# First modulation loaded and multiplied in two halves by features, with the first halves of three projection blocks between them

## The chip, the cores and the metric

The kernel runs on one core of a Trainium2 chip. The metric is the time of one execution on the device in microseconds (us). PE is TensorE, ACT is ScalarE, DVE is VectorE, POOL is GpSimd, SP is SyncE; here SP issues the loads of weights and POOL the small loads.

## The reference, cut to what is needed here

Two transformer blocks over 256 tokens of 1024 features. The change touches only the beginning of the first: the modulation vector `mod` from `c`, the normed and modulated tokens `h`, and the projection `h @ w_in`.

```python
mod = (jax.nn.silu(c) @ w_ada + b_ada).reshape(b, N_MOD, 1, d)     # N_MOD = 6, d = 1024
shift1, scale1, gate1, shift2, scale2, gate2 = (mod[:, i] for i in range(N_MOD))
h = rms_norm(x, norm1_g) * (1 + scale1) + shift1
proj = h @ w_in                                                    # 1024 x 3078
cb, cc, cu, sq, sk, sv, fq, fk, fv, flog = jnp.split(proj, cuts, axis=-1)
...                                                                # attentions, convolution, w_out
h2 = rms_norm(x, norm2_g) * (1 + scale2) + shift2
return x + gate2 * moe_ffn(h2, ...)                                # 32 experts, top 4
```

The second block (an FFT mixer, a pooling mixer, two dense feed-forwards) follows.

## The kernel before, in words

Everything is float32; products that need the precision are made of three matmuls in a rounded format (`mm3`, lines 542 to 544: high times high, high times low, low times high), so weights and activations are split into a rounded high part and the low remainder. For weights ACT makes the high part (`hi`, line 2425) and DVE the low one (`lo`, line 1547), a piece of two 128-row chunks at a time, into five pairs of buffers.

All large weights go through a ring of 16 slots of 1 MB; SP issues the loads in one fixed list and waits, for each, until the slot's former content has been used. At first eight slots are in turn.

The beginning runs so. `w_ada` has 6144 columns. The first 2048 (`shift1`, `scale1`) are loaded as eight units of 128 rows (`ada(0, k)`, 8 KB in a row), the tokens `x` between the second and the third. PE multiplies each unit with the turned `silu(c)` as it lands (`ada_unit`, line 562), the rows of the result lying on four groups of partitions. After the eighth, DVE adds the bias (`mod_done`, line 1551), PE turns the row into columns with four transposes (line 596), and DVE makes the factors `a1` = gain times (1 + scale) and `s1` = shift per feature (lines 1586 and 1589). Meanwhile PE has transposed the normed tokens (`h turned`, line 570). Then ACT and DVE apply `a1` and `s1` to all eight feature chunks (`hT`, lines 2445 and 1594), ACT rounds (`hTH`, line 2455), DVE takes the remainder (`hTL`, line 1606), and PE begins to project.

`project` works through eight blocks of 384 columns (`b`), each in four pieces (`kp`, two feature chunks) for two halves of the tokens (`t`), 12 matmuls to a piece, into three PSUM banks in turn: a bank is taken again when its block has been copied out (`land`). Between the pieces stand the eight units of the next 2048 columns (`ada(1, k)`), the turning of heads (`head_turn`), the cumulated gates (`cumulate`, `turn_cum`) and the logits (`sb_z`), in an order written out by hand for every engine. The attentions, the output projection, the routing and then 32 experts follow; SP loads the experts' weights (`in_w_mlp`, 400 MB) ahead into the ring as slots come free.

Of the kernel before, what the change touches and what calls it, by code (L numbers as in the profile page):

```python
# [7 lines left out]
F32 = mybir.dt.float32  # L8
# [27 lines left out]
IN_WIDE = [384, 384, 390, 384, 384, 384, 384, 384]  # L36
HEADS = [range(4), range(4, 6)]
AB = (0, 2, 1, 3)
# [86 lines left out]
def front_order():  # L125

    order = []
    for n in range(16):
        order.append(("in", n // 2, n % 2))
        if 2 <= n < 10:  # L130
            order.append(("ada", 1, n - 2))
    return order


def ring_order():

    order = [("ada", 0, k) for k in range(8)] + front_order()
# [19 lines left out]
    for n, name in enumerate(order):  # L157
# [9 lines left out]
        uses[s] += 3 if name[0] == "in" and name[1] >= 6 else 1  # L167
# [12 lines left out]
def build(nc, I, out, counts, counting):  # L180
    with ExitStack() as ctx:
# [108 lines left out]
        hT = v1(o_hT, 2048).rearrange("p (k t) -> p k t", k=8)  # L290
# [12 lines left out]
        T2k = v1(o_ws + 2048, 2048).rearrange("p (t n) -> p t n", t=2)  # L303
        o_cT = al(256)
# [23 lines left out]
        mview = PS[:, 3, :].rearrange("p (c q z) -> p q c z", c=4, q=4)  # L328
# [12 lines left out]
        def in_psum(b, t):  # L341
            v = PS[:, (2 * b + t) % 3, 0:384]
            return v if b < 6 else v.rearrange("p (s c) -> p s c", s=3)
# [145 lines left out]
        def piece(st, n):  # L489

            if st == "in":
                name, bufs = ("in", n // 4, n % 4 // 2), in_bufs
# [24 lines left out]
        def emptied(name):  # L517

            kind = name[0]
            if kind in ("in", "out", "abc", "abr", "gate", "up", "down"):  # L520
                st, n = {
                    "in": lambda: ("in", 4 * name[1] + 2 * name[2] + 1),
# [32 lines left out]
        def _(pe):  # L555
# [21 lines left out]
            for k in range(4):  # L577
                ada_unit(0, k, 2)
            pe.wait_ge(*done("xn 1"))
            for m in range(4):  # L580
                turn(lambda i, k: xn[:, i, k * 128:(k + 1) * 128], m, 4 + m, "h turned")
            for k in (4, 5, 6):
                ada_unit(0, k, 2)
# [4 lines left out]
            for k in range(8):  # L588
                pe.transpose(PS[:, 1, 64 + k * NROW:64 + (k + 1) * NROW], strided(A[0:NROW, o_rows:o_rows + 1024], k),
                             CT(C_IE + 128, NROW, 0, NROW))  # L590
            pe.wait_ge(s_load["gq"], 128)
            pe.transpose(PS[:, 0, 128:132], gqrow, CT(C_IE + 192, 4, 64, 68)).then_inc(*P.tick("rows turned"))
            ada_unit(0, 7, 2)
            pe.wait_ge(*done("mod 0"))
            for cc in range(4):
                t = pe.transpose(PS[:, 3, cc * 128:(cc + 1) * 128], modr[:, 0, cc * 128:(cc + 1) * 128], ident)
            t.then_inc(*P.tick("mod turned"))

            P = sig["pe_front"]
            pe.wait_ge(s_load["cw"], 16)  # L600
            pe.wait_ge(s_load["fb"], 16)
            for w in range(2):
                pe.matmul(PS[:, 2, w * 256:w * 256 + 256], sel(0, 3, w, 128), cwr, start=True, stop=True)
            pe.wait_ge(*done("s1"))
            pe.matmul(PS[:, 3, 0:256], sel(0, 3, 2, 128), cwr, start=True, stop=True)
            pe.matmul(PS[:, 3, 256:262], sel(0, 1, 0, 128), fbrow, start=True, stop=True).then_inc(*P.tick("cw spread"))

            def project(*pieces):
                for n in pieces:
                    b, kp, w = n // 4, n % 4, IN_WIDE[n // 4]  # L610
                    _, hi, lo, _, _ = piece("in", n)
                    pe.wait_ge(*done(("in", "lo", n)))
                    if n == 4:
                        pe.wait_ge(*done("cwb"))
                    if b == 0:
                        pe.wait_ge(*done(("hTL", kp)))
                    for t in range(2):
                        if kp == 0 and 2 * b + t >= 3:
                            pe.wait_ge(*done(("land", (2 * b + t - 3) // 2, (2 * b + t - 3) % 2)))
# [15 lines left out]
            def turn_cum():  # L635
                pe.wait_ge(*done("cum kept"))
                for i in range(2):
                    t = pe.transpose(PS[0:6, 7, 256 + i * 128:384 + i * 128], cum[:, i, :], ident)
# [2604 lines left out]
```

## Time and profile before

| | us |
|---|---|
| median of 3 timed executions | 1640.74 |
| lowest, highest | 1639.66, 1645.13 |
| span of the profiled execution, first to last instruction | 1637.1 |
| median less that span | 3.6 |

The profiled execution's time is known by its span; what a timed execution has around it is put at the difference of 3.6 us. In the rows below, starts count from the span's start. The granted clock is 1.00 for TensorE's 2.4 GHz and 0.50 for 1.2 GHz. "DMA share" is the busy share of the 16 DMA engines, which can read a little over 1. A timeline's row may merge several equal instructions (x8). A matmul of full float32 counts as two records, so a unit of four matmuls shows as x8.

### The profile page before, as it was taken

To read this page: it belongs to the slowest core of one execution; us is meant where nothing else is said; L and a number is where in the kernel's file an instruction comes from. 1 tells how busy PE (TensorE), PEld (TensorE's weight loads), DVE (VectorE), ACT (ScalarE), POOL (GpSimd) and SP (SyncE) were. 2 spreads that over 40 slices of the span, in tenths; PEclk is the share of its full clock that TensorE was granted. 3 is DMA by queue.
4 is the path that set the end of the run, shared out by engine and by line. 5 is a ranking of instruction groups with operands and counts; after the bars stand their busy time and mean duration, and the time that the engine had idled before them with its cause. 6 is when DMAs were issued, how large, how long until landed. Compare 5 with 4: busy or idle time off the path is not lost. (4 is left out here: it accounts for less than half of the span.)

```text
span 1637.1 us, 21486 instructions
## 1 busy us (share of the span) xinstructions
PE 1527.4 (93%) x8573; PEld 868.8 (53%) x8573; DVE 667.5 (41%) x960; ACT 454.2 (28%) x754; POOL 99.7 (6%) x114
## 2 busy tenths in 40 slices
PE   6999899999999998999998889887999999999998
PEld 3888633333333333333333323222858998789986
DVE  3576623233222222322222222223866565465654
ACT  3474411101111110111110101002765444354443
POOL 3032000000000000000000000000530002200000
PEclk8999899999999999999999999999999999999999
DMA  9977789999999999999999999999636555466530
GB/s 366 336 222 270 311 331 428 426 425 410 427 425 426 425 426 427 427 425 426 426 427 426 427 425 426 427 427 345 211 103 219 184 192 190 129 207 191 181 103 26
DMA packets 109695, 534.24 MB, mean 326 GB/s; under 512 B 6769, under 2 KB 69896, under 8 KB 83040
## 3 DMA queue, kind: packets, MB, share of 16 engines
q1 hardware_dynamic: 107600, 529.97, 81.7%
q8 instruction: 120, 1.97, 0.5%
q0 software_dynamic: 1936, 1.98, 0.4%
q14 instruction: 39, 0.32, 0.1%
HBM read 530.87 MB, written 1.05 MB: 325 GB/s over the span
## 5 line engine op out<-in xcount | busy, mean ns | idle before, releaser
L937 PE MATMUL ps<-ring,arena 128*64 128x512 f32 x2040 | 490.5, 605 | 21.6 <-DMA ring<-in_w_mlp 19.9
L937 PEld LDWEIGHTS ps<-ring,arena 128*64 128x64 f32 x2040 | 131.4, 137 | 260.0 <-issue 210.0
L955 PE MATMUL ps<-ring,arena 128*64 128x512 f32 x1024 | 229.1, 594 | 16.3 <-DMA ring<-in_w_mlp 9.3
L1547 DVE TENSOR_TENSOR wl<-ring,wh 128x1024 fp32r<-128x1024 f32 x132 | 162.1, 1232 | 134.1 <-ACT wh L2425 134.1
L542 PE MATMUL ps<-hth,wh 128*128 128x256 f32 x704 | 199.8, 284 | 1.5 <-DVE htl L2216 1.4
L543 PE MATMUL ps<-htl,wh 128*128 128x256 f32 x704 | 197.4, 280 | 0.0
L544 PE MATMUL ps<-hth,wl 128*128 128x256 f32 x704 | 196.8, 280 | 0.0
L2016 DVE TENSOR_TENSOR arena<-ps,arena 128x1024 f32<-128x1024 f32 x68 | 83.3, 1224 | 255.6 <-PE ps L962 248.8
L2425 ACT ACTIVATE wh<-ring 128x1024 fp32r<-128x1024 f32 x132 | 139.3, 1060 | 147.1 <-PE ps L544 147.1
L955 PEld LDWEIGHTS ps<-ring,arena 128*64 128x64 f32 x1024 | 74.9, 137 | 163.3 <-issue 140.0
L2041 DVE TENSOR_TENSOR arena<-ps,arena 128x512 f32<-128x512 f32 x34 | 23.5, 692 | 332.4 <-PE ps L955 329.3
L543 PEld LDWEIGHTS ps<-htl,wh 128*128 128x128 f32 x704 | 134.4, 191 | 0.0
L542 PEld LDWEIGHTS ps<-hth,wh 128*128 128x128 f32 x704 | 132.2, 188 | 2.3 <-DVE htl L2216 1.2
L544 PEld LDWEIGHTS ps<-hth,wl 128*128 128x128 f32 x704 | 133.3, 189 | 0.0
L2689 ACT ACTIVATE arena<-arena 128x512 f32<-128x512 f32 (+1 forms) x33 | 20.4, 617 | 307.4 <-DVE arena L2029 307.4
L2710 ACT ACTIVATE obh<-arena 128x512 fp32r<-128x512 f32 x30 | 18.9, 630 | 288.6 <-DVE arena L2041 288.6
L542 PE MATMUL ps<-wh,fth 128*128 128x512 f32 x176 | 69.7, 396 | 0.0
L543 PE MATMUL ps<-wl,fth 128*128 128x512 f32 x176 | 69.5, 395 | 0.0
L544 PE MATMUL ps<-wh,ftl 128*128 128x512 f32 x176 | 69.4, 394 | 0.0
L2670 ACT ACTIVATE arena<-ps,arena 128x256 f32<-128x256 f32 x60 | 30.6, 561 | 123.0 <-PE ps L908 115.7
L3079 POOL MEMSET arena<- 128x1144 f32 x1 | 1.1, 1059 | 990.9 <-DVE htl L2216 990.9
L542 PE MATMUL ps<-wp,ht 128*128 128x384 f32 (+1 forms) x128 | 45.9, 359 | 1.5 <-DVE wp L1547 1.4
(442 smaller groups left out, 1835.4 us busy)
## 6 DMA issues: line engine op xcount, KB each, us to landing
ring<-in_w_mlp SPq DMA_DIRECT2D x190, 2048.0 KB, 27.7
ring<-in_w_ada SPq DMA_DIRECT2D x24, 1024.0 KB, 10.7
ring<-in_ffn_w_gate SPq DMA_DIRECT2D x22, 1024.0 KB, 5.5
ring<-in_ffn_w_up SPq DMA_DIRECT2D x22, 1024.0 KB, 5.4
ring<-in_ffn_w_down SPq DMA_DIRECT2D x22, 1024.0 KB, 4.9
ring<-in_w_in SPq DMA_DIRECT2D x10, 768.0 KB, 11.9
ring<-in_w_in_ab SPq DMA_DIRECT2D x6, 1024.0 KB, 11.6
ring<-in_w_out SPq DMA_DIRECT2D x4, 1024.0 KB, 5.1
```

The costliest lines, as they stand in the source:

```text
L542: pe.matmul(o, lh, rh, start=first, stop=False)
L543: pe.matmul(o, lh, rl, start=False, stop=False)
L544: return pe.matmul(o, ll, rh, start=False, stop=last)
L937: t = pe.matmul(PS[64 * g:64 * g + 64, HB[hb][ns], :], x[:, k8, :], u[:, f:f + 512], start=False, stop=k8 == 7)
L955: t = pe.matmul(PS[64 * g:64 * g + 64, 3, :], a4[:, kc, 64 * kg:64 * kg + 64], u[:, c, g * 512:(g + 1) * 512], start=k8 == 0, stop=k8 == 7)
L1547: dve.tensor_tensor(l, src, h.bitcast(F32), ALU.subtract).then_inc(*V.tick((st, "lo", n)))
L2016: dve.tensor_tensor(x, PS[:, b:b + 2, :], x, ALU.add).then_inc(*tick(name))
L2041: dve.tensor_tensor(OBF, PS[:, bank, :], G2R, ALU.mult).then_inc(*tick(n_f))
L2425: act.activation(h, src, ACT.Copy).then_inc(*S.tick((st, "hi", n)))
L2670: act.activation(XGT[b % 2][:, k, :], PS[:, bank, (k % 2) * 256:(k % 2) * 256 + 256], ACT.Identity, scale=a2[:, k:k + 1], bias=sh2[:, k:k ...
L2689: act.activation(SIG[:, 0:n], GLU[:, 0:n], ACT.Sigmoid, scale=1.702).then_inc(*Q.tick(name))
L2710: act.activation(OBH[0], OBF, ACT.Copy).then_inc(*SM.same())
```

## The change

The 2048 columns of the first modulation are cut by features: `modA` is `shift1` and `scale1` of features 0 to 511, `modB` of 512 to 1023. Each half is four units of 256 rows by 1024 columns, a unit in two loads of 128 rows, in which a row gives two runs of 512 columns (2 KB). `x` is loaded before them. After `modA` PE projects the pieces of features 0 to 511 of blocks 0, 1 and 2 (six pieces, in six banks, since each block stays open), with the units of `modB` between them; then the second halves. `a1`, `s1`, `hTH` and `hTL` are made by halves and by chunk, ACT rounding straight from the turned tokens (`xT`, now copied out of PSUM) with the factors applied. The eight units of the second modulation move later. Small things move along: a first square root on ACT ahead of the tokens, biases of the modulation in another order on POOL, the cumulated gates into bank 6.

```diff
+IN_BANKS = [(0, 1), (4, 5), (2, 6), (0, 1), (2, 0), (1, 2), (0, 1), (2, 0)]
+PIECES = [(b, kp) for kps in ((0, 1), (2, 3)) for b in range(3) for kp in kps]
+PIECES += [(b, kp) for b in range(3, 8) for kp in range(4)]
...
 def front_order():
 
-    order = []
-    for n in range(16):
-        order.append(("in", n // 2, n % 2))
-        if 2 <= n < 10:
-            order.append(("ada", 1, n - 2))
-    return order
+    order = [("modA", k) for k in range(4)] + [("in", 0, 0), ("in", 1, 0), ("modB", 0), ("modB", 1), ("in", 2, 0)]
+    order += [("modB", 2), ("modB", 3), ("in", 0, 1), ("in", 1, 1)]
+    units = [(2, 1)] + [(b, hf) for b in range(3, 8) for hf in range(2)]
+    for n, mods in enumerate(((0,), (1,), (2, 3), (4, 5), (6, 7))):
+        order += [("ada", 1, k) for k in mods] + [("in", *units[n])]
+    return order + [("in", *u) for u in units[5:]]
...
+            def mod_unit(part, k, bank):
+                u = rows_of((part, k), 2)
+                pe.wait_ge(*landed((part, k)))
+                for q in range(2):
+                    for c in range(2):
+                        p = 64 * q + 32 * c
+                        t = pe.matmul(PS[p:p + 32, bank, :], cTp[:, 2 * k + c, :], u[:, c, q * 512:(q + 1) * 512],
+                                      start=k == 0, stop=k == 3)
+                t.then_inc(*P.tick((part, k)))
+
+            def mod_turned(h):
+                b, v = MODS[h]
+                o = 3 * h, 16 - 16 * h
+                pe.wait_ge(*done(f"mod {'AB'[h]}"))
+                for cc in range(4):
+                    t = pe.matmul(PS[:, o[0], o[1] + 2 * cc:o[1] + 2 * cc + 2], modr[:, b, cc * 128:(cc + 1) * 128],
+                                  S_[:, :, 0].bitcast(F32), start=True, stop=True)
...
-            project(0, 1, 2, 3)
-            ada_unit(1, 0, 6)
-            project(4, 5)
-            ada_unit(1, 1, 6)
...
+            project(0, 1)
+            pe.wait_ge(*done("cwb"))
+            mod_unit("modB", 0, 3)
+            project(2, 3)
+            for k in (1, 2, 3):
+                mod_unit("modB", k, 3)
+            project(4)
+            mod_turned(1)
+            project(5, 6, 7, 8, 9)
+            pe.wait_ge(*done("fB"))
+            ada_unit(1, 0, 7)
             project(10, 11)
...
+            h_part(0, 1)
             h_low(0)
+            los(0)
             h_low(1)
...
+            h_part(2, 3)
+            h_low(2, 3)
+            los(1, 2)
+            los(3, 4, 5)
+            mod_done("B", 3)
+            los(6)
+            a1s1(1)
+            h_part(4, 5)
+            h_low(4, 5)
+            los(7)
+            h_part(6, 7)
+            h_low(6, 7)
+            los(8, 9)
...
+            h_high(0, 1)
+            his(1)
+            h_high(2, 3)
             his(2)
...
             taps()
-            his(5)
+            his(3, 4, 5, 6, 7)
+            h_high(4, 5, 6, 7)
+            his(8, 9)
...
+            def mod_half(part, k):
+                for c in range(2):
+                    rows = I["w_ada"][0][256 * k + 128 * c:256 * k + 128 * c + 128, 0:2048]
+                    fill((part, k), lambda u: u[:, 1024 * c:1024 * c + 1024].rearrange("p (q n) -> p q n", q=2),
+                         rows.rearrange("p (q h n) -> p h q n", q=2, h=2)[:, "AB".index(part[-1]), :, :])
```

On SP, from the first loads on, this stood before (`w_ada` 128x2048 is a unit of a modulation, `w_in` 128x4x384 half a block, the second `const` a table of 512 KB):

```order
L3112 DMA ring<-in_w_ada 128x2048 x2
L3119 DMA arena<-in_x 128x2x1024
L3112 DMA ring<-in_w_ada 128x2048 x6
L3112 DMA ring<-in_w_in 128x4x384 x2
L3119 DMA arena<-in_const 128x1024
L3112 DMA ring<-in_w_in 128x4x384
L3112 DMA ring<-in_w_ada 128x2048
```

And this stands there now (128x2x512 is half a unit of `modA` or `modB`):

```order
L3176 DMA arena<-in_x 128x2x1024
L3169 DMA ring<-in_w_ada 128x2x512 x8
L3169 DMA ring<-in_w_in 128x4x384 x2
L3169 DMA ring<-in_w_ada 128x2x512 x4
L3169 DMA ring<-in_w_in 128x4x390
L3169 DMA ring<-in_w_ada 128x2x512 x4
L3169 DMA ring<-in_w_in 128x4x384
L3176 DMA arena<-in_const 128x1024
```

Ahead of the first half block of `w_in` now stand `x` and four units of `w_ada`, where `x` and eight stood; the other four come in twos behind half blocks.

On PE, from the first unit of the modulation to the first projection matmul (L542), this stood before (L570 is the transposing of the tokens, L586 to L592 that of small rows, L596 the turn of the modulation, L603 to L606 the spreading of the convolution's taps):

```order
L562 MATMUL ps<-ring,arena 32x512 x16
L570 MATMUL ps<-arena 128x128 x16
L562 MATMUL ps<-ring,arena 32x512 x12
L586 MATMUL ps<-arena 128x7 x8
L589 MATMUL ps<-arena 128x7 x8
L592 MATMUL ps<-arena 128x4
L562 MATMUL ps<-ring,arena 32x512 x4
L596 MATMUL ps<-arena 128x128 x4
L603 MATMUL ps<-arena 128x256 x2
L605 MATMUL ps<-arena 128x256
L606 MATMUL ps<-arena 128x6
L542 MATMUL ps<-wp_51,ht_49 128x384
```

And this stands there now, from the second of the two turns of small rows (L595 is a unit of `modA`, L581 the tokens, L604 the turn of the modulation, L553 the first projection matmul):

```order
L614 MATMUL ps<-arena 128x7 x8
L595 MATMUL ps<-ring,arena 32x512 x4
L581 MATMUL ps<-arena 128x128 x16
L595 MATMUL ps<-ring,arena 32x512 x4
L623 MATMUL ps<-arena 128x4
L595 MATMUL ps<-ring,arena 32x512 x4
L627 MATMUL ps<-arena 128x256
L604 MATMUL ps<-s,arena 128x2 x4
L630 MATMUL ps<-arena 128x256
L632 MATMUL ps<-arena 128x256
L633 MATMUL ps<-arena 128x6
L553 MATMUL ps<-wp_51,ht_49 128x384
```

Four units stand ahead of the first projection matmul where eight stood, and the turn is four matmuls of two columns instead of four transposes.

On DVE, from the bias of the first modulation on, this stood before (L1551 adds the bias, L1547 is a weight's low part, L1586 and L1589 are `a1` and `s1`, L1594 `hT`, L1606 `hTL`):

```order
L1551 TENSOR_TENSOR arena<-ps,arena 128x512
L1547 TENSOR_TENSOR wp_52<-ring,wp_51 128x768
L1586 SCALAR_TENSOR_TENSOR arena<-ps,arena 128x8
L1589 COPY arena<-ps 128x8
L1594 TENSOR_SCALAR arena<-ps,arena 128x256 x4
L1606 TENSOR_TENSOR ht_50<-arena,ht_49 128x512 x2
L1547 TENSOR_TENSOR wp_54<-ring,wp_53 128x768
```

And this stands there now (L1599 the bias of the first half, L1604 and L1606 `a1` and `s1`, L1612 `hT`, L1619 `hTL` of one chunk, L1593 a weight's low part):

```order
L1599 TENSOR_TENSOR arena<-ps,arena 128x512
L1604 SCALAR_TENSOR_TENSOR arena<-ps,arena 128x4
L1606 COPY arena<-ps 128x4
L1612 TENSOR_SCALAR arena<-arena 128x256 x2
L1619 TENSOR_TENSOR ht_50<-arena,ht_49 128x256
L1593 TENSOR_TENSOR wp_52<-ring,wp_51 128x768
L1619 TENSOR_TENSOR ht_50<-arena,ht_49 128x256
L1612 TENSOR_SCALAR arena<-arena 128x256 x2
L1619 TENSOR_TENSOR ht_50<-arena,ht_49 128x256 x2
L1593 TENSOR_TENSOR wp_54<-ring,wp_53 128x768
```

The first weight's low part now stands behind the factors and the first chunk's remainder, and all chunks of features 0 to 511 stand ahead of the second weight's low part.

## Rows read from the trace of the kernel before

**Rows 1.** The page: the span, then the DMA rate over 40 slices.
```profile
span 1637.1 us, 21486 instructions
GB/s 366 336 222 270 311 331 428 426 425 410 427 425 426 425 426 427 427 425 426 426 427 426 427 425 426 427 427 345 211 103 219 184 192 190 129 207 191 181 103 26
```

**Rows 2.** The page's groups: expert matmuls (count, busy, mean ns, idle before and its releaser).
```profile
L937 PE MATMUL ps<-ring,arena 128*64 128x512 f32 x2040 | 490.5, 605 | 21.6 <-DMA ring<-in_w_mlp 19.9
```

**Rows 3.** Stretches around the first expert: PE's busy us, clock, DMA share, GB/s.
```profile
196.00:200.00 4.00, 3.85 (x20) 0.54 0.03 12
212.00:216.00 4.00, 4.00 (x22) 1.00 0.95 389
```

**Rows 4.** Stretches: busy us (instructions) by engine, PE's granted clock, DMA share, GB/s.
```profile
0.00:36.00 36.00, 21.39 (x110) 9.09 (x110) 10.38 (x28) 9.74 (x17) 15.48 (x35) 0.90 0.95 363
36.00:60.00 24.00, 24.00 (x133) 20.75 (x133) 12.82 (x17) 11.62 (x17) 2.85 (x3) 0.93 1.03 400
60.00:90.00 30.00, 30.00 (x205) 25.95 (x204) 17.55 (x32) 19.87 (x28) 6.11 (x12) 1.00 0.93 260
400.00:1000.00 600.00, 562.61 (x2788) 197.99 (x2786) 157.39 (x212) 65.27 (x128) 0.00 (x0) 0.99 1.01 426
```

**Rows 5.** PE's timeline, 5 to 40 us: start, us, line, form, count, [idle before, releaser].
```profile
6.93 1.93 PE L562 MATMUL ps<-ring,arena 128*32 128x512 f32 x8 [2.99 <-DMA ring<-in_w_ada]
9.96 1.93 PE L562 MATMUL ps<-ring,arena 128*32 128x512 f32 x8 [1.10 <-DMA ring<-in_w_ada]
18.35 1.94 PE L562 MATMUL ps<-ring,arena 128*32 128x512 f32 x8 [1.00 <-DMA ring<-in_w_ada]
26.45 1.06 PE L562 MATMUL ps<-ring,arena 128*32 128x512 f32 x8 [1.41 <-DMA ring<-in_w_ada]
29.06 1.94 PE L562 MATMUL ps<-ring,arena 128*32 128x512 f32 x8
36.02 0.67 PE L542 MATMUL ps<-wp,ht 128*128 128x384 f32 x1
38.73 0.52 PE L544 MATMUL ps<-wp,ht 128*128 128x384 f32 x1
39.51 0.34 PE L544 MATMUL ps<-wp,ht 128*128 128x384 f32 x1
```

**Rows 6.** Timeline of ACT and VectorE, from the tokens' arrival to the weights' split.
```profile
12.94 1.06 ACT L2431 ACTIVATE arena<-arena 128x1024 f32<-128x1024 f32 x1 [10.28 <-DMA arena<-in_x]
31.13 0.69 DVE L1551 TENSOR_TENSOR arena<-ps,arena 128x512 f32<-128x512 f32 x1 [1.47 <-PE ps L562]
33.38 1.90 DVE L1594 TENSOR_SCALAR arena<-ps,arena 128x256 f32<-128x256 f32 x4
35.19 0.68 DVE L1606 TENSOR_TENSOR ht<-arena,ht 128x512 fp32r<-128x512 f32 x1
37.11 0.95 DVE L1547 TENSOR_TENSOR wp<-ring,wp 128x768 fp32r<-128x768 f32 x1
```

**Rows 7.** Timeline of POOL, 0 to 37 us: the issue of the taps' load.
```profile
12.04 0.51 POOL L2992 DMA_DIRECT2D arena<-in_conv_w  x1
```

**Rows 8.** Timeline at 185 us: the same kind of small turn through S.
```profile
185.29 0.99 PE L846 MATMUL ps<-s,arena 128*128 128x2 f32 x8
```

**Rows 9.** PE's timeline, 44 to 104 us: units of the second modulation (L562).
```profile
46.08 1.07 PE L562 MATMUL ps<-ring,arena 128*32 128x512 f32 x8
51.45 1.06 PE L562 MATMUL ps<-ring,arena 128*32 128x512 f32 x8
62.34 1.07 PE L562 MATMUL ps<-ring,arena 128*32 128x512 f32 x8
71.25 3.64 PE L562 MATMUL ps<-ring,arena 128*32 128x512 f32 x32
```

**Rows 10.** SyncE's stretches: PE's granted clock, DMA share, GB/s.
```profile
80.00:90.00 10.00, 1.00 1.08 206
29.00:33.00 4.00, 0.51 1.05 350
```

More of the change, by code:

```diff
@@ L166, in ring_order @@
         at += 1
-        uses[s] += 3 if name[0] == "in" and name[1] >= 6 else 1
+        uses[s] += {"modA": 2, "modB": 2, "in": 3 if name[0] == "in" and name[1] >= 6 else 1}.get(name[0], 1)
         before = [prior[s]]
@@ L576, in _ @@
             pe.wait_ge(*done("cT"))
[L577 to L583, printed above, removed]
+            def mod_unit(part, k, bank):
[14 more added lines that the diff above has]
+                                  S_[:, :, 0].bitcast(F32), start=True, stop=True)
+                t.then_inc(*P.tick(f"mod {'AB'[h]} turned"))
+            mod_unit("modA", 0, 2)
             pe.wait_ge(s_load["rows"], 16 * NROW)
@@ L597, in _ @@
-            t.then_inc(*P.tick("mod turned"))
-            P = sig["pe_front"]
+                t = pe.transpose(PS[:, 1, 64 + k * NROW:64 + (k + 1) * NROW], strided(A[0:NROW, o_rows:o_rows + 1024], k),
+                                 CT(C_IE + 128, NROW, 0, NROW))
+            t.then_inc(*P.tick("rows turned"))
+            mod_unit("modA", 1, 2)
+            pe.wait_ge(*done("xn 1"))
+            for m in range(4):
+                turn(lambda i, k: xn[:, i, k * 128:(k + 1) * 128], m, 4 + m, "h turned")
@@ L600, in _ @@
+            mod_unit("modA", 2, 2)
+            pe.wait_ge(s_load["gq"], 128)
+            pe.transpose(PS[:, 0, 128:132], gqrow, CT(C_IE + 192, 4, 64, 68)).then_inc(*P.tick("gq turned"))
+            mod_unit("modA", 3, 2)
             pe.wait_ge(s_load["cw"], 16)
             pe.wait_ge(s_load["fb"], 16)
[L602 to L605, printed above, removed]
@@ L606, in _ @@
-            pe.matmul(PS[:, 3, 256:262], sel(0, 1, 0, 128), fbrow, start=True, stop=True).then_inc(*P.tick("cw spread"))
+            pe.matmul(PS[:, 3, 0:256], sel(0, 3, 0, 128), cwr, start=True, stop=True)
+            pe.wait_ge(*done("S"))
+            mod_turned(0)
+            pe.matmul(PS[:, 3, 256:512], sel(0, 3, 1, 128), cwr, start=True, stop=True)
+            pe.wait_ge(*done(("xT", 3)))
+            pe.matmul(PS[:, 7, 0:256], sel(0, 3, 2, 128), cwr, start=True, stop=True)
+            pe.matmul(PS[:, 7, 256:262], sel(0, 1, 0, 128), fbrow, start=True, stop=True).then_inc(*P.tick("cw spread"))
@@ L621, in project @@
                             k = 2 * kp + c
[L622 removed]
+                            if b == 0 and t == 0:
+                                pe.wait_ge(*done(("hTL", k)))
+                            i = mm3(pe, PS[:, IN_BANKS[b][t], 0:w], hTH[:, k, t * 128:(t + 1) * 128],
                                     hTL[:, k, t * 128:(t + 1) * 128], hi[:, c, :], lo[:, c, :], k == 0, k == 7)
@@ L642, in head_turn @@
                 pe.wait_ge(*done(("headed", kind)))
-                pe.wait_ge(*done(("sb add", 0) if kind else "fB"))
+                if kind:
+                    pe.wait_ge(*done(("sb add", 0)))
+                else:
+                    pe.wait_ge(*done("a1 B"))
+                    for t in range(2):
+                        pe.wait_ge(*done(("land", 1, t)))
                 for m in range(3):
@@ L3008, in _ @@
             small("cw", cwr, I["conv_w"][0, :, :])
+            for q in range(4):
+                small("ab", modr[32 * q:32 * q + 1, 1, :], I["b_ada"][:, 2048 + 512 * q:2560 + 512 * q])
             small("rb", rbrow, I["router_b"])
```

243 lines of the change are left out of this document (116 added, 127 removed).

## The prediction

> **What bounds the kernel now.** Start with the page's 40 slices: the long middle of the program runs at 425 to 428 GB/s without a break [rows 1]. Those are the experts' weights, and the groups say that PE waits there for DMA [rows 2]. So the end of the program follows from the moment at which that stream runs without a stop. The short stretches around the first expert show when: from 196 to 200 us DMA is idle (share 0.03), the ring being full, and at 212 it is back at 0.95 [rows 3]. It restarts when PE begins to use the first expert's weights, and since loading had stopped before, whatever brings PE there earlier brings everything behind it forward by as much.
>
> What brings PE there? From 36 to 90 us it is busy all the time, from 0 to 36 only 21.4 us of 36 [rows 4]. PE's timeline shows that beginning: the units of the modulation follow their loads (idle, released by DMA), the eighth starts at 29.06, and the first projection matmul at 36.02 [rows 5]. So the front is: wait for 9 MB, then a chain of small steps, then PE without a gap. Every microsecond by which gapless work starts earlier counts, less the work that is put back into it.
>
> **When the first half of the modulation is there.** The first, second and fourth unit start at 6.93, 9.96 and 18.35, released by their loads; `x` arrived between, at 12.94 [rows 5, 6]. From 9.96 to 26.45 six loads of 1 MB arrived, 2.75 us each, 381 GB/s. The new list has `x` and then four units, five times 1 MB again, so the fourth unit of `modA` lands at about 18.35. A unit takes PE 1.93 us at 1.2 GHz and 1.06 us at 2.4 GHz [rows 5]. PE has by then turned rows and tokens: `x` arrives at about 6.93 instead of 12.94, and normed tokens, small rows and third unit fit before 18.35. The unit ends between 19.4 and 20.3. The biases could be late: the four loads of them that come last on POOL are issued behind the taps, so at about 12, where now the taps are [rows 7]; they have over 7 us until they are needed. I take 20.2, near the later end, since 2 KB runs replace 8 KB runs.
>
> **From there to the first projection matmul.** Adding the bias 0.69 and two hand-overs 0.19 (31.13 less the end of the unit at 31.00, and as much again) [rows 5, 6]. The turn through `S` does not stand there now; the same kind took 0.99 us at full clock [rows 8], and up to twice that at half clock: 1.45 taken. `a1` and `s1` 0.27. So the factors stand at 22.8. On DVE follow two chunks of `hT` (half of 1.90: 0.95), one `hTL` (0.38, half of 0.68 with its fixed part), and the low part of the first weight (0.95), with hand-overs 2.35 us [rows 6]. ACT makes `hTH` beside it. PE begins at 25.15 instead of 36.02: **10.9 us earlier**.
>
> **What is put back.** Four units of `modB` now lie between projections: 1.06 for the first, then 0.91 each (four in 3.64) [rows 9], 3.8 us. The second turn: 1.0. The taps' spreading stays ahead of the projections. A wait of about 0.3 for chunks 4 to 7: after the turn PE has piece 5 (2.15 us, two pieces and a unit being 5.37) [rows 9], in which DVE must make `a1`, `s1`, two `hT` and two `hTL`, 2.0 us. The half clock lasts to about 39 now, 3 us into the projections [rows 5]; I assume as much after the new start, so no difference. Sum: 10.9 - 3.8 - 1.0 - 0.3 = **5.8 us**. In places of the trace: the pieces that now end with the fourth unit of the second modulation at 63.4 [rows 9] would end at about 57.5.
>
> Work that costs nothing here: copying the tokens out of PSUM (2 copies each on ACT and DVE, 0.6 us each) lies in the wait for `modA`; the root ahead of the tokens moves a table load under the load of `x`. ACT and DVE are busy 11.6 and 12.8 of 24 us beside the projections [rows 4]; the rounding moved in there does not fill them. The six banks let blocks 0 to 2 stay open; block 3 takes the banks of block 0, copied out 4 pieces (8.6 us) earlier.
>
> **Does DMA keep up?** At 381 GB/s the third and fourth unit of `modB` land at 32.9 and 35.6 (behind `modA`: three half blocks of 0.8 MB and four units). PE, by the sum, comes to the fourth at 38.3: 2.7 us to spare. The last unit of the second modulation ends 25.5 MB of the list, at 71; PE comes to that pair at 75. So the lead, ample now, shrinks to 3 or 4 us.
>
> One rule on runs: the row of 80 to 90 us, in which the columns of the last two blocks are read in runs of 512 bytes, shows 206 GB/s at a full DMA share; the row from 29 to 33, with runs of 1.5 KB, 350 [rows 10]. The Trainium skill ("DMA: Bandwidth & Descriptors", Specifications) says transfers reach line rate from 512 bytes on. By that rule the 2 KB runs would cost nothing and the sum would stay at 5.8 us; by the 350 of the row it would be the first rival below. The trace does not agree with the rule at 512 bytes.
>
> **The rivals.**
>
> *DMA's lead is used up.* If the 25.5 MB come at 350 GB/s, `modA` lands 1.2 us later and the last pair of the second modulation at 77, some 1 us after PE: the gain is 5.8 - 1.2 - 0.8 = 3.8 us, and with gaps from slots freed late 1 to 4: 1637 to 1640. For it: the row of 350, and the short lead. Against: 400 GB/s from 36 to 60, where both kinds of load are mixed [rows 4].
>
> *The clock falls more.* PE is idle or lightly loaded between `modA` and the projections. Now a like stretch puts it at half clock from 29 to 39 [rows 5]. If the low clock covers the turn, two pieces and the first unit of `modB` as well, that is 0.5 + 1.7 + 0.9 = 3.1 us: gain 2.7, 1638.0. The Trainium skill ("TensorE: Matmul & The Clock Gate", HAM oscillation) tells of this: waits for DMA between bursts let every burst begin cold. By that rule this rival's 1638.0 would be the time; the trace agrees so far as the half clock before 39 us shows.
>
> *Short runs make it slower.* If the 2 KB runs came at the 206 GB/s of 512-byte runs, four units would take 20.3 us instead of 11.0; `modA` 9.3 us later, `modB` 18.7, and PE would wait 6.7 us more at its fourth unit: 16 lost against 5.8, 1651. It turns at 4.2 us lost per half, 275 GB/s. For it: that row; against: 350 at 1.5 KB.
>
> **How the numbers follow.** Forecast (PE without a gap from 25 us, gain 4 to 8): 0.62. DMA's lead 0.20. Clock 0.10. Short runs 0.06, other losses on that side 0.02. The profiled execution would have a span of 1637.1 - 5.8 = 1631.3; with the 3.6 us around it, which is also how it stands to the median before, 1634.9. A measurement of this kernel tells about 0.3% (4.9 us) from no change: the forecast's gain is over it in some five sixths of its share, 0.52 in all; the rest of it with the two middle rivals, 0.40; slower 0.08. The range: 8 us of gain (the unit at 19.4, no loss of clock) to almost none, 1632 to 1640.5.
>
> **What would show it.** First projection matmul at 25.2 (24 to 27); the fourth unit of `modA` at 18.4; PE without waits for `ring` loads from 28 to 80 us (else the first rival); half clock ending by 29 (else the second); 2 KB loads at 370 GB/s or more (else the third); the first expert some 6 us earlier, with DMA idle before it as now. It is wrong if PE gets its lead at 57 us and the first expert does not keep it, which would mean that a chain other than PE's sets the front.

## The result, and the profile after

The kernel after takes 1639.05 us (median of 20 executions, 1632.82 to 1644.41), the kernel before, run beside it, 1642.77 (20, 1639.13 to 1646.84): ratio 0.998, interval 0.9971 to 0.9988, a gain of 3.7 us by the medians and 2.0 to 4.8 by the interval, where 5.8 were forecast. Two more groups of runs gave 1639.17 against 1642.36 and 1639.09 against 1642.45. The profiled execution of after has the lowest time of its 20, so its span is no measure of the change, and that it lies beside the 1631.3 of the forecast is luck; places inside it can be compared.

The page of after (span, DMA rate, the queue that brings program code, the experts' matmuls; [rows 1, 2]):

```profile
span 1631.0 us, 21560 instructions
...
GB/s 351 380 218 280 289 392 426 426 409 409 428 425 426 426 427 426 427 426 426 425 425 426 426 425 428 426 426 347 200 103 224 193 190 181 130 215 186 181 104 27
...
q8 instruction: 121, 1.98, 0.5%
...
L983 PE MATMUL ps<-ring,arena 128*64 128x512 f32 x2040 | 487.8, 603 | 22.6 <-DMA ring<-in_w_mlp 20.5
```

The middle still runs at 425 to 428 GB/s; what bounds it is the same. PE's timeline of the beginning of after, answering to [rows 5, 9] (start, us, line, form, count, idle before and its releaser):

```profile
10.39 1.94 PE L595 MATMUL ps<-ring,arena 128*32 128x512 f32 x8 [6.38 <-DMA ring<-in_w_ada]
12.26 1.02 PE L611 MATMUL ps<-arena 7*128 7x7 f32 x8
13.13 1.08 PE L614 MATMUL ps<-arena 7*128 7x7 f32 x8
14.14 1.94 PE L595 MATMUL ps<-ring,arena 128*32 128x512 f32 x8
16.00 3.68 PE L581 MATMUL ps<-arena 128*128 128x128 f32 x16
19.61 1.09 PE L595 MATMUL ps<-ring,arena 128*32 128x512 f32 x8
20.78 1.06 PE L595 MATMUL ps<-ring,arena 128*32 128x512 f32 x8
22.82 1.02 PE L604 MATMUL ps<-s,arena 128*128 128x2 f32 x8 [0.35 <-DVE arena L1599]
26.30 0.49 PE L553 MATMUL ps<-wp,ht 128*128 128x384 f32 x1 [1.27 <-DVE wp L1593]
29.46 0.52 PE L554 MATMUL ps<-wp,ht 128*128 128x384 f32 x1
30.05 0.34 PE L553 MATMUL ps<-wp,ht 128*128 128x384 f32 x1
37.62 2.78 PE L595 MATMUL ps<-ring,arena 128*32 128x512 f32 x24
54.54 1.06 PE L573 MATMUL ps<-ring,arena 128*32 128x512 f32 x8
```

The first projection matmul is at 26.30 instead of 36.02. Units of `modB` and of the second modulation show no wait for `ring`. From 10.39 to 20.78 PE hardly waits for DMA: the third and fourth unit of `modA` (19.61 and 20.78) stand there without idle time. PE itself is late, since units, small turns and tokens run at 1.2 GHz (1.94, 1.02, 1.08, 3.68 us). The loads are late too, but less: the second half of the fourth unit landed at 19.45, where 18.35 was forecast. Beside it ACT and DVE, as in [rows 6]:

```profile
6.93 1.06 ACT L2492 ACTIVATE arena<-arena 128x1024 f32<-128x1024 f32 x1 [2.96 <-DMA arena<-in_x]
...
23.96 0.16 DVE L1604 SCALAR_TENSOR_TENSOR arena<-ps,arena 128x4 f32<-128x4 f32 x1 [1.28 <-PE ps L604]
...
25.29 0.95 DVE L1593 TENSOR_TENSOR wp<-ring,wp 128x768 fp32r<-128x768 f32 x1
```

DVE waits 1.28 us for the turn and only then makes the weight's low part, for which PE waits 1.27 us. The stretches of after ([rows 3, 4]: engines' busy us, then clock, DMA share, GB/s):

```profile
0.00:36.00 36.00, 24.23 (x130) 17.13 (x131) 16.30 (x38) 14.46 (x25) 16.64 (x34) 0.95 0.98 345
36.00:60.00 24.00, 23.81 (x146) 19.92 (x144) 14.15 (x24) 11.12 (x17) 4.03 (x7) 1.00 1.04 402
60.00:90.00 30.00, 30.00 (x208) 24.09 (x208) 16.45 (x30) 21.79 (x30) 7.19 (x14) 1.00 1.07 319
400.00:1000.00 600.00, 562.20 (x2817) 195.84 (x2817) 154.90 (x209) 65.34 (x128) 0.00 (x0) 1.00 1.01 426
190.00:194.00 4.00, 3.87 (x23) 3.17 (x23) 3.73 (x12) 0.00 (x0) 0.00 (x0) 0.57 0.24 102
```

Ahead of the first expert DMA is idle again: at a share of 0.24 from 190 to 194 us, at 0.00 from 192 to 196. What came of the lead by then is best followed at fixed operations. "Gate row" is the first spreading of the gate vector behind the attentions (L781 before, L827 after), "first" and "last" are the first and last matmul of an expert's first product (L937, L983).

| profiled kernel | first projection | full clock from | gate row | first | last | first to last |
|---|---|---|---|---|---|---|
| before | 36.0 | 39.3 | 165.1 | 204.9 | 1123.8 | 918.9 |
| before, again (e5) | 35.5 | 40.4 | 165.3 | 203.7 | 1123.2 | 919.4 |
| after | 26.3 | 30.0 | 160.8 | 197.0 | 1118.3 | 921.3 |
| after, again (e1) | 26.0 | 29.5 | 160.4 | 199.3 | 1120.5 | 921.2 |
| after, again (e13) | 26.0 | 29.9 | 160.5 | 196.8 | 1120.6 | 923.8 |

The lead is 4.6 us at the gate row, by the means. Then the experts of after take 1.8 to 4.9 us longer, though nothing of them was changed. A stop of PE in the second expert has that size. PE of after there, and the queue that brings program code in the 0.1 us from 250.8:

```profile
249.73 1.03 PE L1001 MATMUL ps<-ring,arena 128*64 128x512 f32 x4
253.40 1.08 PE L1001 MATMUL ps<-ring,arena 128*64 128x512 f32 x4 [2.64 <-issue]
```

```profile
q8 instruction: 1, 0.02, 65.4%
```

In a series of 16 equal matmuls PE stands still for 2.64 us after the second, and waits for nothing that the profile shows ("issue"). It stops at 250.76; one packet of code passes between 250.8 and 250.9; PE goes on at 253.40. In before, a packet passed between 259.0 and 259.1, while PE was working:

```profile
257.57 4.96 PE L955 MATMUL ps<-ring,arena 128*64 128x512 f32 x21
```

The same is seen at every such stop. From 190 to 1140 us the 17 profiles of this case have 81 stops of over 1 us that the profile puts down to "issue" or to PE's own sequencer ("PEq"). Ahead of every restart the last code packet had begun 2.3 to 3.1 us earlier (median 2.8), while in that stretch such packets come only every 11 us on average.

### The profile page after: what moved, and what is told of

It is laid out like the page before. It is cut to its first block and busy times, and to the rows that moved or that the text cites. A ratio compares the mean times of both kernels' runs of the same rounds, so it can differ in the third digit from the quotient of the medians.

```text
span 1631.0 us, 21560 instructions
## 1 busy us (share of the span) xinstructions
PE 1520.5 (93%) x8585; PEld 862.8 (53%) x8585; DVE 671.2 (41%) x973; ACT 455.8 (28%) x759; POOL 102.1 (6%) x117
## 3 DMA queue, kind: packets, MB, share of 16 engines
q8 instruction: 121, 1.98, 0.5%
q0 software_dynamic: 2000, 1.98, 0.4%
## 5 line engine op out<-in xcount | busy, mean ns | idle before, releaser
L983 PE MATMUL ps<-ring,arena 128*64 128x512 f32 x2040 | 487.8, 603 | 22.6 <-DMA ring<-in_w_mlp 20.5
L983 PEld LDWEIGHTS ps<-ring,arena 128*64 128x64 f32 x2040 | 129.5, 136 | 261.2 <-issue 212.1
L1593 DVE TENSOR_TENSOR wl<-ring,wh 128x1024 fp32r<-128x1024 f32 x132 | 162.1, 1232 | 133.6 <-ACT wh L2484 133.5
L553 PE MATMUL ps<-hth,wh 128*128 128x256 f32 x704 | 199.6, 284 | 1.9 <-DVE htl L2275 1.9
L1001 PEld LDWEIGHTS ps<-ring,arena 128*64 128x64 f32 x1024 | 73.0, 137 | 168.2 <-issue 138.8
L553 PEld LDWEIGHTS ps<-hth,wh 128*128 128x128 f32 x704 | 132.1, 188 | 2.6 <-DVE htl L2275 1.5
L553 PE MATMUL ps<-wh,fth 128*128 128x512 f32 x176 | 69.8, 396 | 0.0
L553 PE MATMUL ps<-wp,ht 128*128 128x384 f32 (+1 forms) x128 | 46.1, 360 | 2.9 <-DVE wp L1593 2.7
```

What stands on the lines that cost most here:

```text
L553: pe.matmul(o, lh, rh, start=first, stop=False)
L983: t = pe.matmul(PS[64 * g:64 * g + 64, HB[hb][ns], :], x[:, k8, :], u[:, f:f + 512], start=False, stop=k8 == 7)
L1001: t = pe.matmul(PS[64 * g:64 * g + 64, 3, :], a4[:, kc, 64 * kg:64 * kg + 64], u[:, c, g * 512:(g + 1) * 512], start=k8 == 0, stop=k8 == 7)
L1593: dve.tensor_tensor(l, src, h.bitcast(F32), ALU.subtract).then_inc(*V.tick((st, "lo", n)))
```

## The experiments

**e1: after, unaltered.**

> The changed kernel once more, unaltered. Theory (the front gives 4.3 us and all of it reaches the end; the 6.1 us between the two profiled spans contain chance): the output projection's first gate row (L827, at 160.81 in the first profile, 165.05 before) starts again within 0.4 us of 160.8, while the first expert's matmul (L983, 197.00 then) may lie 1 to 4 us later; time 3 to 5 us under the kernel before, ratio 0.997 to 0.998. Rival (a wait inside the experts takes part of the gain): the gain at L827 stays 4.3 but the time is only 1 to 3 us lower, and the stretch from the first to the last expert matmul is longer by the rest.

Measured 1639.17 (12 runs), 0.9979 (0.9967 to 0.9991). The gain is real and about 3 us; the profiled span of 1631.0 is not reproduced (1634.0). The gate row stood at 160.4, and the stretch from the first to the last expert matmul was 921.2 us, again 2.3 longer than in the profile of before: the sign of the rival.

**e2: the weight's low part ahead of the factors on DVE.**

```diff
+            lo("in", 0)
...
             a1s1(0)
...
-            los(0)
```

> The low part of the first weight made before the factors, in VectorE's idle 1.28 us behind the first bias. Theory (the first projection waits for VectorE, 1.27 us on that low part): first projection matmul at 25.4 instead of 26.30, L827's counterpart 0.5 to 0.9 us earlier, time about 0.5 to 0.9 us lower. Rival (PE is bound by something behind it, the loads): first matmul earlier, L827's counterpart unmoved.

Measured 1637.83 (8 runs), 0.9967 (0.9952 to 0.9981). PE's timeline:

```profile
15.71 2.75 PE L581 MATMUL ps<-arena 128*128 128x128 f32 x16
...
24.48 0.66 PE L553 MATMUL ps<-wp,ht 128*128 128x384 f32 x1 [0.71 <-DVE ht L1619]
...
27.50 0.39 PE L553 MATMUL ps<-wp,ht 128*128 128x384 f32 x1
```

The wait for `wp` is gone; what is late next is the chunk's remainder (0.71 us). The first projection comes 1.8 us earlier (of which some 0.9 from the tokens' turn, 2.75 instead of 3.68 us), the gate row is at 158.9.

**e3: 22 and 10 idle transposes, results unused, to keep PE busy ahead of the first and the fourth unit.**

```diff
...
+            warm(22)
             mod_unit("modA", 0, 2)
...
+            warm(10)
             mod_unit("modA", 3, 2)
```

> Idle transposes into an unused bank, 22 ahead of the first unit of modA and 10 ahead of the fourth, so that PE's clock is up before the tokens are turned. Theory (modA ended at 21.84 instead of the forecast 20.2 because PE turned rows and tokens at 1.2 GHz): the 16 transposes of the tokens take about 2 us instead of 3.68, modA ends at 20.2 to 20.6, first projection matmul at 24.7 to 25.2. Rival (runs of 2 KB land late and PE only waits): the fourth unit shows idle time released by DMA and still ends at 21.5 or later; the first projection matmul stays within 0.3 us of 26.3.

Measured 1636.86 (6 runs), 0.9965 (0.9953 to 0.9977).

```profile
4.28 4.96 PE L610 MATMUL ps<-arena 128*128 128x128 f32 x22 [0.27 <-DVE arena L1637]
...
13.12 1.94 PE L595 MATMUL ps<-ring,arena 128*32 128x512 f32 x8
...
25.38 0.69 PE L553 MATMUL ps<-wp,ht 128*128 128x384 f32 x1 [0.40 <-DVE wp L1599]
29.39 0.52 PE L553 MATMUL ps<-wp,ht 128*128 128x384 f32 x1
```

The first unit now takes 1.07, but the second 1.94 again, and projections run at 1.2 GHz until 29.9. `modA` ended at 20.94 and the first projection came at 25.38, each 0.9 us earlier than in after but later than expected here, and since the half clock lasted 4.6 us, the front won next to nothing (gate row 160.5). Yet this kernel was 2.3 us faster than e1: not by what it was made for. Its experts hold the clue (below).

**e4: both, and eight transposes right ahead of the first projection.**

```diff
...
+            pe.wait_ge(*done(("xT", 2)))
+            for _ in range(8):
+                pe.transpose(PS[:, 6, 0:128], ident, ident)
```

> Both edits, and eight idle transposes ahead of the first projection matmul, which should keep the clock up. Theory: first projection matmul at 23.7 to 24.3, its first 12 matmuls at 0.34 instead of 0.52 us each; L827's counterpart 2.5 to 4 us earlier than 160.8, the time by as much under the changed kernel, 1632 to 1636. Rival (loads, or VectorE's chain behind the first chunk, take over): PE waits for ring loads or for the second piece's weight, and under 1.5 us arrives at L827.

Measured 1638.38 (12 runs), 0.9977 (0.9968 to 0.9986); missed.

```profile
24.66 1.97 PE L642 MATMUL ps<-arena 128*128 128x128 f32 x8
26.28 0.67 PE L553 MATMUL ps<-wp,ht 128*128 128x384 f32 x1
```

The transposes ran at half clock themselves (0.25 us each) and held PE up. The clock had fallen before, while PE was busy with the taps' small matmuls: the first of them took 0.69 us a pair (20.62), the next 1.03 (22.62).

**e5: before, unaltered, a second profile.**

> The kernel before, unaltered, for a second profile. The forecast's miss has two parts so far: the front gained 4.3 us where 5.8 were forecast (gate row at 160.8 instead of 165.05 us), and in all five profiles with the change the first to the last expert took 933 to 934 us, where the one profile of before has 931.4. Theory: that 2.4 us is chance of the one profile; the stretch will be 932.5 to 935 here, and the gate row stands at 165.0 to 165.3. Rival (the experts take back part of the gain because loading resumes otherwise): 930.5 to 932 again.

Gate row 165.3; the stretch as this expectation counts it (first matmul of the first expert's first product to the last of the last expert's second product) 933.5 beside 931.4: chance, by that measure. Counted as in the table above it is 919.4 beside 918.9, and 921.2 to 923.8 with the change: not chance. The start of every expert's second product shows the place: after leads before by 7.8 us in the first, 5.5 in the third, and 5.5 in the last; between the second's first and last matmul lies the stop. On the way from the third to the last the lead falls to 3.5 and rises to 8.3, since both kernels have more stops there (after at 460, 620 and 965 us), which leave nothing at the end.

**e6: no projections between the units of `modB`.**

```diff
-            project(0, 1)
             pe.wait_ge(*done("cwb"))
-            mod_unit("modB", 0, 3)
-            project(2, 3)
-            for k in (1, 2, 3):
+            for k in range(4):
                 mod_unit("modB", k, 3)
-            project(4)
+            project(0, 1, 2, 3, 4)
```

> The kernel after with the four units of modB ahead of the first projection piece, so that nothing is projected under their loads; loads, halves and factors stay as they are. Theory (the gain is the projecting that goes on while modB is on its way): the first projection matmul moves from 26.3 to 37.5 to 39 us, the gate row from 160.8 to 168 to 171, the time 7 to 10 us above the kernel after, so slower than the kernel before by 4 to 7, since the half-size units and the second turn stay paid. Rival (work before 30 us runs at half clock and most of the gain comes from elsewhere: tokens first, factors by halves): gate row at 163 or less, the time within 3 us of the kernel after.

Measured 1646.18 (10 runs), ratio to before 1.0014 (1.0002 to 1.0025), so 3.0 us above before where 4 to 7 were expected, and 7.1 us above the kernel after; gate row 169.6.

```profile
28.48 3.64 PE L595 MATMUL ps<-ring,arena 128*32 128x512 f32 x16 [3.61 <-ACT arena L2561]
33.66 1.07 PE L595 MATMUL ps<-ring,arena 128*32 128x512 f32 x8 [1.54 <-DMA ring<-in_w_ada]
37.05 1.93 PE L595 MATMUL ps<-ring,arena 128*32 128x512 f32 x8 [2.33 <-DMA ring<-in_w_ada]
38.91 0.69 PE L553 MATMUL ps<-wp,ht 128*128 128x384 f32 x1
...
262.18 2.37 PE L998 MATMUL ps<-ring,arena 128*64 128x512 f32 x10 [2.37 <-issue]
```

The projecting under `modB`'s loads is the gain; without it the change costs. The gate row comes 8.8 us later than in after, and the stop still stands at the same matmul: it goes with the program, not with the moment.

**e7: before, with the tokens loaded first.**

```diff
-            ada(0, 0)
-            ada(0, 1)
             small("x", X, I["x"].rearrange("a (t p) d -> p (a t) d", p=128))
-            for k in range(2, 8):
+            for k in range(8):
                 ada(0, k)
```

> The kernel before with one line moved: the tokens are loaded ahead of all units of the modulation instead of behind the second. Theory: the chain from the eighth unit (29.06 us) sets the start of the projections, the tokens have long been turned by then; the eighth unit stays at 29.0 to 29.3, the first projection matmul at 36.0 (35.7 to 36.3), the gate row at 165 (164.6 to 165.5), the time within 1.5 us of before. Rival (the order of the tokens is itself part of the gain): gate row at 164 or earlier.

Measured 1644.78 (10 runs), 1.0007 (0.9994 to 1.002): no difference. First projection 35.83, gate row 164.7. Tokens first gain nothing by themselves.

**e8: before, each unit of the first modulation in two loads with 2 KB runs.**

```diff
...
+                for h in range(2):
+                    fill(("ada", 0, k), lambda u: u.rearrange("p (q h n) -> p h q n", q=2, h=2)[:, h, :, :],
+                         I["w_ada"][0][k * 128:k * 128 + 128, 0:2048].rearrange("p (q h n) -> p h q n", q=2, h=2)[:, h, :, :])
```

> The kernel before with each unit of the first modulation loaded in two transfers, in which a row gives two runs of 2 KB, instead of one transfer with 8 KB in a row; order and bytes are the same. It measures the price of the short runs by itself. Theory (the 361 GB/s read from the kernel after, against 381 before, is due to the runs): the eighth unit starts at 29.9 to 30.7 instead of 29.06, the first projection matmul at 36.9 to 37.7. Rival (the runs cost nothing; the slower list of the kernel after comes from what else is loaded in it, the half blocks with 1.5 KB runs and the small loads): eighth unit at 28.9 to 29.3.

```profile
9.30 1.94 PE L562 MATMUL ps<-ring,arena 128*32 128x512 f32 x8 [5.33 <-DMA ring<-in_w_ada]
12.46 1.93 PE L562 MATMUL ps<-ring,arena 128*32 128x512 f32 x8 [1.22 <-DMA ring<-in_w_ada]
...
28.59 1.06 PE L562 MATMUL ps<-ring,arena 128*32 128x512 f32 x8 [1.64 <-DMA ring<-in_w_ada]
...
31.30 1.94 PE L562 MATMUL ps<-ring,arena 128*32 128x512 f32 x8
38.60 0.66 PE L542 MATMUL ps<-wp,ht 128*128 128x384 f32 x1 [0.28 <-DVE ht L1606]
```

A single run, 1641.06. Eighth unit 31.30: two loads with short runs for one cost, more than I expected, 2.2 us for 8 MB; the run doesn't separate the runs' length from the number of loads. But they cost it at the start (the first unit 9.30 instead of 6.93; 334 against 412 GB/s from 4 to 12 us); the six loads between the second and the seventh unit took 16.1 us, before 16.5. So it isn't a rate that holds everywhere, and what of it the kernel after pays, where the tokens come first, this run doesn't tell.

**e9 and e10: after, with 32 and 16 small transposes ahead of the first unit, where PE waits for DMA anyway.** The gate rows below show that the front gains nothing by them; what is left is that they move the code behind them.

```diff
+            for _ in range(32):
+                pe.transpose(PS[:, 3, 0:8], sc, CT(C_IE + 128, 8, 0, 8))
             mod_unit("modA", 0, 2)
```

> The kernel after with 32 small transposes (8 columns, result unused) on TensorE ahead of the first unit of modA, where it waits for DMA anyway; everything later in TensorE's program lies 32 transposes further back. Theory: the lead falls from 7.8 to 5.5 us in the second expert because TensorE runs out of program code there: in four of the kernels its code queue moves one packet (16 KB) just when it stops, it resumes 2.5 us later, always at the same matmul of the program. Shifted code moves the stop: none over 1 us at the second expert's third matmul, first to last expert 931 to 932 us, the front unchanged (gate row 160.3 to 161), the median 2 to 2.5 us under the kernel after (some 1637). Rival (the stop belongs to the data: the weights, the DMA phase, or the routing of that expert): the stop of 2.6 us stands at the same matmul, 933.5 to 934.5 us, time as after.

> The same with 16 transposes. Theory (place in the code): the stop at the second expert's third matmul moves by the count, to another place or under other work, so it isn't at that matmul with 2.6 us. Rival (data): at the same matmul as before, 2.6 us. The front is unchanged by both (gate row 160.3 to 161).

e9 1638.24 (7 runs), 0.9969 (0.9957 to 0.9981); e10 1636.97 (5 runs), 0.996 (0.9947 to 0.9974). Gate rows 160.8 and 161.2. The second expert of e9:

```profile
251.00 7.04 PE L1003 MATMUL ps<-ring,arena 128*64 128x512 f32 x32
```

and of e10, where a short stop stands ahead of the series:

```profile
254.91 3.65 PE L1003 MATMUL ps<-ring,arena 128*64 128x512 f32 x16 [0.66 <-PEq L561]
```

First to last is 918.8 in e9 and 919.6 in e10, as in before. Stops stand elsewhere now. Those of e9, and of e3, which has 32 additional transposes too, but of another kind and partly elsewhere in the front:

```profile
777.35 3.22 PE L1003 MATMUL ps<-ring,arena 128*64 128x512 f32 x14 [2.53 <-issue]
985.99 4.94 PE L1003 MATMUL ps<-ring,arena 128*64 128x512 f32 x22 [1.48 <-issue]
```

```profile
775.98 4.51 PE L1007 MATMUL ps<-ring,arena 128*64 128x512 f32 x20 [2.00 <-issue]
983.84 4.94 PE L1007 MATMUL ps<-ring,arena 128*64 128x512 f32 x22 [1.36 <-issue]
```

The same number of added instructions gives the same places.

**e11: e2 with the 32 transposes.**

> The order of the second experiment (the first weight's low part ahead of the factors on DVE) together with the 32 transposes. Theory: both gains add up: gate row at 158.5 to 159.3 (1.5 to 2 us ahead of the kernel after) and no stop in the second expert (2.4 us), so the median is 3.5 to 4.5 us under the kernel after, about 1635, ratio to before 0.9950 to 0.9960. Rival (either of the two is taken back later): 1637 or more.

Measured 1637.08 (5 runs), 0.996 (0.9947 to 0.9973); gate row 158.7, first to last 919.5. Gate row and experts are as the theory has them, the median gained 2 us less than it says.

**e12: before, with the 32 transposes.**

> The kernel before with the same 32 transposes ahead of its first unit of the modulation. It has stops of this kind itself, at 628, 925, 970 and 1044 us, none in the first ten experts, in all four profiles of it. Theory (place in the code): these places move, except that of 970, which stands in every kernel at the same operation; the time stays within 2.5 us of before, in either direction, since which place a stop falls on is not known beforehand. Rival (data): the stops stay at the same matmuls.

Measured 1643.31 (10 runs), 1.0004 (0.9995 to 1.0013). The stops of 628, 925 and 1044 us are gone. Others stand in their stead, and of those the two longest

```profile
754.79 5.74 PE L957 MATMUL ps<-ring,arena 128*64 128x512 f32 x25 [1.79 <-issue]
834.87 5.37 PE L957 MATMUL ps<-ring,arena 128*64 128x512 f32 x24 [1.19 <-PEq L550]
```

are where e10 has its own (1.91 us each, at 753.00 and 833.02): before with 32 and after with 16 come to the same places. The stop of 970 us stays in every kernel.

**e13, e14, e15: after, after with 16, and e2 with 16, in one group.**

> The kernel after, unaltered, beside the next two on the same chip, so that the price of the stop in the second expert is read from one group of runs. Theory: it has the stop, ratio to before 0.9975 to 0.9984.

> The kernel after with 16 small transposes in front, again, beside the kernel after. Theory (the stop of 2.2 us in the second expert reaches the end, as the last expert shows): ratio to before 0.9960 to 0.9970, that is 1.5 to 3 us under the kernel after in the same group. Rival (the stop is made up for behind the experts, or the earlier median was chance): within 1 us of the kernel after.

> The order of the second experiment with 16 transposes. Theory (both add up): 1 to 2 us under the one with 16 transposes alone, ratio to before 0.9948 to 0.9960, the gate row at 158.7 to 159.5. Rival (no sum, as the median of the sum with 32 transposes was only as good as the shift alone): the same time as with 16 transposes alone, within 0.7 us.

e13 0.9977 (0.9968 to 0.9986, 11 runs), e14 0.9972 (0.9962 to 0.9982, 9), e15 0.9969 (0.9956 to 0.9982, 7). By the medians 1639.09, 1637.31 and 1637.30. The intervals overlap: medians alone don't tell the 2 us, and the sum of e15 missed again, its gate row (159.7) too. The stop of e13 was 3.46 us long; e14 had one of 1.76 and e15 of 1.34 ahead of the second expert's series, where e10 had 0.66, so 16 is a poorer shift than 32.

What blurs the medians goes with the clock: a run's time is the lower, the higher its mean granted clock, and that differs from run to run (0.980 to 0.992). A line through the 198 runs of these experiments and of before beside them, with one common slope and one offset for each of ten kernels or pairs of kernels, has -0.60 us per 0.001 of clock and leaves a scatter of 1.6 us. At equal clock, against before, with two standard errors: after -3.0 ± 0.8, 16 transposes -4.0 ± 1.0, 32 (e9 and e3) -5.9 ± 1.0, e2 -4.1 ± 1.2, e2 with a shift (e11 and e15) -6.0 ± 1.0, e4 -4.3 ± 1.0, e7 +0.9 ± 1.1, e12 +0.3 ± 1.1, e6 +2.9 ± 1.1. So 32 transposes that do nothing are worth 2.9 ± 1.1 us to the kernel after: the size of the stop. At equal clock the kernel with 32 of them, and e2 with a shift, beat both kernels.

Why does this stop reach the end of the program, and later ones not? The stretch from 350 to 400 us, some 100 us behind the stop, tells (after, then e9; engines' busy us, clock, DMA share, GB/s):

```profile
350.00:400.00 50.00, 49.06 (x266) 16.12 (x259) 18.21 (x24) 6.35 (x13) 0.00 (x0) 1.00 0.97 398
```

```profile
350.00:400.00 50.00, 49.05 (x261) 16.18 (x261) 18.21 (x24) 6.95 (x14) 0.00 (x0) 1.00 1.00 418
```

| profile | stop in the second expert, us | GB/s, 350 to 400 us | first to last, us |
|---|---|---|---|
| e9, e3 (32) | none | 418, 417 | 918.8, 919.1 |
| e11 (e2 with 32) | none | 416 | 919.5 |
| e10 (16) | 0.66 | 409 | 919.6 |
| e15 (e2 with 16) | 1.34 | 406 | 920.3 |
| e14 (16) | 1.76 | 400 | 921.1 |
| after, e1 | 2.64, 2.64 | 398, 392 | 921.3, 921.2 |
| e2 | 2.64 | 395 | 921.8 |
| e13 (after) | 3.46 | 383 | 923.8 |
| e6, another front | 2.37 | 394 | 923.1 |
| e4 | none; 1.48 in the third | 404 | 921.9 |
| before, e5, e7, e8 | none | 414, 414, 417, 412 | 918.9, 919.4, 919.0, 918.8 |
| e12 (before with 32) | 0.74 | 414 | 919.5 |

By and large, the longer the stop, the slower the loads in that stretch, and the longer the experts. From 500 to 1000 us all 17 profiles move 426 GB/s, whatever stops they have there, and PE waits for the experts' loads: 31 us behind 500 in after, 25 in e9, which has 7.5 us more of stops there. So, by these sums, a late stop takes the place of a wait for DMA, and the early one delays the loads themselves.

## Why the prediction was wrong

Projecting under the loads of `modB` is the gain, as forecast (e6), but two steps failed: the first projection came about 1 us late, and the experts did not keep the lead. Forecast were 5.8 us, measured about 3.4 (medians of three groups: 3.7, 3.2, 3.4; 3.0 ± 0.8 at equal clock). That the time lies at the first rival's 1637 to 1640 is luck: its gaps did not occur.

- **`x` at about 6.93, factors, first projection.** `x` came at 6.93. The step that failed here is "normed tokens, small rows and third unit fit before 18.35". PE needed 7.4 us for small rows, second unit and tokens at 1.2 GHz (12.26 to 19.61), so the third unit ended at 20.7 and `modA` at 21.84 instead of 20.2, and DVE's weight stood behind it. The first projection was at 26.0 to 26.3 instead of 25.15. The load was late as well, at 19.45, and so a quick PE could not have ended `modA` before 20.5 (19.45 and 1.06). Of no weight: the two hand-overs of 0.13 behind the unit make 0.26, not 0.19.
- **Put back: 3.8 + 1.0 + 0.3.** The gate row, less the first projection, less half the stretch at half clock behind it (at half speed half the time is lost), is 127.4 in before and e5 (165.1 - 36.0 - 1.7) and 132.6 to 132.7 in after and e1. So 5.3 us were put back, 5.1 forecast: right. The wait for chunks 4 to 7 did not come where I put it; the units of the second modulation, now singly or in pairs, cost some more instead (1.92 a pair, where four took 3.64 [rows 9]).
- **Half clock "as much after the new start".** From the first projection it lasts 3.0 to 6.2 us over all profiles, in after 3.7, before 3.3. Right here, though the spread moves the gate row of single profiles by up to 1.6 us (half of 3.2). The second rival (the low clock covers turn, two pieces and a unit) did not occur: the turn took 1.02 us, and full clock came back at 30.0, not by 29, but 3.7 us into projections that began 1.2 us late.
- **DMA's lead.** No PE wait for `ring` from 28 to 80 us, though the list ran slower than the 381 GB/s taken (367 from 12 to 28). The loads of `modA` in 2 KB runs, from the landing of `x` at 6.91 to 19.45, ran at 334, under the 370 that were to tell the third rival; what they lost, 1.1 us, hid behind PE's own delay. The fourth unit of `modB` landed at 37.2 and PE came to it at 39.4, 2.2 us to spare where 2.7 were forecast; the last of the second modulation landed at 71.2, as forecast. So neither the first rival's gaps nor the third's occurred.
- **"The first expert some 6 us earlier", and everything behind it.** It was 4.4 to 8.1 us earlier, but the first step of the argument, that whatever brings PE there earlier brings everything behind it forward by as much, failed: the stop of 2.64 to 3.46 us in the second expert took 2 to 3 us back. The forecast took the stream of loads to run without a stop from 212 us on; the rates from 350 to 400 us (383 to 398 GB/s in the three profiles of after) show that it could still be delayed there. This term was in no rival. Nothing in the trace of before could give its place; that such stops exist could be read there (1.65 to 4.03 us at 628 and 970).
- **The sum.** 4.6 at the gate row (the 10.9 us of earlier start were 9.9, counting half of the half clock; less 5.3), some 1.4 between gate row and first expert (mean 37.8 us over 12 profiles with the front halves, 39.2 over 5 without; single ones scatter from 36.2 to 40.7, so part of it may be chance), less 2.1 to 2.9 in the experts: 3.1 to 3.9.
- **The time around the span.** The 3.6 us were no constant: a run's time is mostly 1.7 to 2.1 us above its own span, so the profiled execution of before took some 1639 and lay below its median. Of the 4.2 us between forecast and result, 2.0 come from the median of three that I started from (1640.74, now 1642.77), the rest from the gain.

That the stop is a wait for program code rests on the packet that begins 2.3 to 3.1 us ahead of each of 81 restarts, and on the places that move with the count of instructions. The Trainium skill ("Advanced Engine Details and Errata", ISA Cache) gives a line of 16 KB, 256 instructions, for the cache of a program's instructions. The trace agrees on the size: 121 packets, 1.98 MB, 16.4 KB each. Why one packet comes in time and another not, and why 2.3 to 3.1 us pass from the packet to the next matmul, stays open; no run changed the branches that stand around these series.

## What to carry to other kernels

Work that can go on under a load is worth what it fills: the same halves without projections between them lost 7 us against the version with them. Before a gain of a few us is credited to an edit, follow the lead at fixed operations through the program; where it drops, look for a stop without releaser, for a code packet 2 to 3 us ahead of its end, and for slower loads behind it, and try the same kernel with some idle instructions in front. When such gains are compared, fit the time against each run's granted clock; medians of 5 to 12 runs hide 2 us.

## What was not expected of the hardware

- PE stops for 1 to 4 us at places of the program that move when instructions are added ahead of them: 2.37 to 3.46 us in five profiles of after and its variants with equal code length, at the same matmul; none there with 32 more. Each of the 81 stops over 1 us ends 2.3 to 3.1 us after a code packet begins.
- TensorE's clock was at half speed in the first projections, or fell to it within 1.2 us (e13, e15), whatever PE did in front: also after 22 and 10 full transposes, and with eight more right ahead of them (0.25 us each, at 1.2 GHz already). It rose between 27.4 and 31.5 us where the first projection stood at 24.4 to 26.3.
- Two transfers with 2 KB runs for one with 8 KB cost 2.4 us until the first unit is there, and then nothing per unit (e8, one profile).
